# Head of the expert stage: sums of the samples behind slot 0, head 1's queries and half of its search ahead of the loop

### Which function is being tuned?

```python
x = x + (ga * ya + gb * yb) @ w_out
h = rmsnorm(x, norm_ffn)
q = (h @ wq).reshape(blk, 8, 256)                        # 8 heads
s1, s2 = q[..., :128] @ keys[:, 0], q[..., 128:] @ keys[:, 1]
sc1, i1 = lax.top_k(s1, 16); sc2, i2 = lax.top_k(s2, 16)
sc, sel = lax.top_k(all 256 sums of a sc1 and a sc2, 16)
idx = (i1 * 128 + i2)[sel]; g = softmax(sc)
x = x + sum over 8 heads x 16 of g * gelu(u[idx] @ h) * v[idx]
```

### What does the change do?

TensorE does head 1's queries behind head 0's scores, ahead of out(0, 1), and head 1's scores behind out(0, 1). The samples' sums move behind outputs 0. VectorE's search of unit 0 and of unit 1 are both `early_experts`, in two halves of eight experts, written as generators: out(0, 1) and the samples' gate come between the halves of unit 0, and the first half of unit 1 runs ahead of the loop. The second half of unit 1 runs from turn 5. The two copies move into turns 0 and 1, out(2, 1) and out(3, 1) to turns 2 and 3, the samples' sums to 4, the norm to 7 and 10. Steps for rows, head 2's queries and head 2's scores go from 8, 9, 10, 12, 13, 15 to 11, 12, 13, 14, 15, 17; ScalarE's turn for all of them is n+2. The search of unit 2 begins in turn 19 instead of 18, and has four steps a turn instead of three. The accumulation banks of the slots' sums change. Counts of semaphores follow.

```diff
@@ -62,7 +62,7 @@
 SLOTS = len(SLOT)
 TILE_FIRST = (0, P, 2 * P)
 TILE_LAST = (P - 1, 2 * P - 1, SLOTS - 1)
-SUM_BANK = (4, 6, 4)
+SUM_BANK = ((5, 6), (7, 4), (5, 6))
 
 
 LATE_HEADS = TOPK * (P_HEADS - 3) + 9
@@ -77,12 +77,12 @@
 
 def projection_steps():
 
-    steps = {0: [("queries", 1, 0, 0, P)], 1: [("queries", 1, 1, 0, P)], 2: [("scores", 1, (0,))]}
+    steps = {}
     for first in range(3):
-        steps[8 + first] = [("rows", first)]
+        steps[11 + first] = [("rows", first)]
     for hh in range(2, P_HEADS):
         begun = TOPK * (hh - 2) - (2 if hh == P_HEADS - 1 else 0)
-        at = (2, 6, 10) if hh > 2 else (12, 13, 15)
+        at = (2, 6, 10) if hh > 2 else (14, 15, 17)
         steps[begun + at[0]] = [("queries", hh, 0, 0, TOKENS)]
         steps[begun + at[1]] = [("queries", hh, 1, 0, TOKENS)]
         steps[begun + at[2]] = [("scores", hh, (0, 1))]
...
@@ -1128,19 +1128,27 @@
             queries(0, 0, 0, P)
             queries(0, 1, 0, P)
             scores(0, (0,))
+            queries(1, 0, 0, P)
+            queries(1, 1, 0, P)
             out(0, 1)
+            scores(1, (0,))
             sample_mla()
             out(1, 1)
             pe.wait_ge(sem("mixed"), since("mixed") + 2)
             out_samples(0)
             out_samples(1)
             out(2, 1)
-            pe.wait_ge(sem("aux_free"), since("aux_free") + 4 + marks["sums"])
-            for half in range(2):
-                b = aux.fill()
-                aux.filled(pe.matmul(ps[0:SAMPLES, b, :], cst("sel8"), hp[2][:, half * 512:(half + 1) * 512], start=True, stop=True))
             out(3, 1)
             marks["x", 1] = aux.n
+
+            def samples_summed():
+
+                pe.wait_ge(sem("aux_free"), since("aux_free") + 4 + marks["sums"])
+                for half in range(2):
+                    b = aux.fill()
+                    assert b not in SUM_BANK[0]
+                    aux.filled(pe.matmul(ps[0:SAMPLES, b, :], cst("sel8"), hp[2][:, half * 512:(half + 1) * 512], start=True, stop=True))
+                marks["x", 2] = aux.n
...
@@ -1213,6 +1221,8 @@
 
             for n in range(SLOTS):
                 outputs(n)
+                if n == 0:
+                    samples_summed()
                 for step in STEPS.get(n, ()):
                     if step[0] == "queries":
                         queries(*step[1:])
...
@@ -1714,24 +1724,30 @@
             b = aux.read()
             aux.emptied(dve.tensor_copy(ht[:, 0:4, 0:P], ps[:, b, :].rearrange("p (c t) -> p c t", c=4)))
 
-            def first_rows(k, wide):
+            def eight_rows(u, k, wide):
 
                 eight = slice(8 * k, 8 * k + 8)
                 split = lambda ap: ap.rearrange("p (s i) -> p s i", s=2)[:, :, eight]
                 dve.tensor_scalar(iw[:, 8 * k:8 * k + 8], ctopi[:, eight], 4 if wide == TOPK else 3, None, ALU.logical_shift_right)
                 then(dve.tensor_scalar(iw[:, TOPK + 8 * k:TOPK + 8 * k + 8], ctopi[:, eight], wide - 1, None, ALU.bitwise_and))
+                yield
                 then(dve.tensor_copy(split(sel), split(iw)))
+                yield
                 picks = hot[:, 256:256 + 16 * wide].rearrange("p (s i j) -> p s i j", s=2, j=wide)
                 then(dve.tensor_tensor(picks, bc(split(sel), 3, wide), bc(bc(cst("iota")[:, 0:wide], 1, 8), 1, 2), ALU.is_equal))
+                yield
                 then(dve.tensor_tensor(picks, picks, bc(topf.rearrange("p (s j) -> p s j", s=2)[:, :, 0:wide], 2, 8), ALU.mult))
+                yield
                 then(dve.tensor_reduce(split(sel), picks, AX.X, ALU.add))
-                dve.scalar_tensor_tensor(out=idx[:, 8 * k:8 * k + 8], in0=sel[:, 8 * k:8 * k + 8], scalar=float(N_KEYS),
+                yield
+                at = TOPK * u + 8 * k
+                dve.scalar_tensor_tensor(out=idx[:, at:at + 8], in0=sel[:, 8 * k:8 * k + 8], scalar=float(N_KEYS),
                                          in1=sel[:, TOPK + 8 * k:TOPK + 8 * k + 8], op0=ALU.mult, op1=ALU.add).then_inc(sem("idx_ready"), 1)
 
-            def first_experts():
-
-                dve.wait_ge(sem("scores_out"), since("scores_out") + SCORES_AT[0, 0])
-                halves = [keysc[:, 0, 0, half, :] for half in range(2)]
+            def early_experts(u):
+
+                dve.wait_ge(sem("scores_out"), since("scores_out") + SCORES_AT[u, 0])
+                halves = [keysc[:, u, 0, half, :] for half in range(2)]
                 grid = lambda ap, n: ap.rearrange("p (i j) -> p i j", i=n)
                 for k in range(2):
                     at = [slice(TOPK * half + 8 * k, TOPK * half + 8 * k + 8) for half in range(2)]
...
@@ -1739,24 +1755,31 @@
                     for half in range(2):
                         last = dve.max(top[:, at[half]], halves[half])
                     then(last)
+                    yield
                     for half in range(2):
                         last = dve.max_index(topi[:, at[half]], top[:, at[half]], halves[half])
                     then(last)
+                    yield
                     dve.tensor_scalar(topf[:, at[0]], topi[:, at[0]], layer_off[:, 1:2], None, ALU.add)
                     dve.tensor_copy(topf[:, at[1]], topi[:, at[1]])
                     sums = cand[:, 0:n * n]
                     then(dve.tensor_tensor(grid(sums, n), bc(top[:, 0:n], 2, n), bc(top[:, TOPK:TOPK + n], 1, n), ALU.add))
                     if k == 1:
                         then(dve.match_replace(sums, ctop[:, 0:8], sums, -3e38))
+                    yield
                     eight = slice(8 * k, 8 * k + 8)
                     then(dve.max(ctop[:, eight], sums))
+                    yield
                     then(dve.max_index(ctopi[:, eight], ctop[:, eight], sums))
-                    first_rows(k, n)
+                    yield
+                    yield from eight_rows(u, k, n)
+                    yield
                     if k == 0:
                         for half in range(2):
                             last = dve.match_replace(halves[half], top[:, at[half]], halves[half], -3e38)
                         then(last)
-                dve.tensor_scalar(wexp[:, 0:TOPK], ctop, ctop[:, 0:1], None, ALU.subtract).then_inc(sem("experts_shifted"), 1)
+                        yield "first found"
+                dve.tensor_scalar(wexp[:, TOPK * u:TOPK * u + TOPK], ctop, ctop[:, 0:1], None, ALU.subtract).then_inc(sem("experts_shifted"), 1)
 
             def best_experts(u):
 
...
+            for said in early_experts(0):
+                if said == "first found":
+                    out(0, 1)
+                    sample_gated()
             out(1, 1)
-            ahead = best_experts(1)
-            for half in range(2):
-                copy4(hp[2][:, half * 512:(half + 1) * 512])
+            ahead = early_experts(1)
+            for said in ahead:
+                if said == "first found":
+                    break
 
             def late_tiles(n):
 
-                if n == 2:
-                    out(2, 1)
-                elif n == 3:
+                if n < 2:
+                    copy4(hp[2][:, n * 512:(n + 1) * 512])
+                elif n < 4:
+                    out(n, 1)
+                elif n == 4:
                     for half in range(2):
                         b = aux.read()
                         xs = x[0:SAMPLES, 2, half * 512:(half + 1) * 512]
                         aux.emptied(dve.tensor_tensor(xs, xs, ps[0:SAMPLES, b, :], ALU.add))
-                elif n == 4:
-                    out(3, 1)
-                elif n == 6:
+                elif n == 7:
                     px_mean(1, slice(46, 48))
-                elif n == 7:
+                elif n == 10:
                     px_rows((1, 2))
                 elif n == 40:
 
@@ -1907,7 +1932,7 @@
                     inputs(n)
                 if j == 0:
                     weights(u)
-                for _ in range(0 if n < 7 or n in (TOPK, TOPK + 1) else 4 if n < 12 else 3):
+                for _ in range(0 if n < 5 or TOPK <= n < TOPK + 3 else 4 if n < 2 * TOPK else 3):
                     next(ahead, None)
                 late_tiles(n)
                 if n == SAMPLE_QUERIES:
@@ -2230,12 +2255,15 @@
             queries_out(0, 0, 0, P)
             queries_out(0, 1, 0, P)
             scores_out(0, (0,))
+            queries_out(1, 0, 0, P)
+            queries_out(1, 1, 0, P)
+            scores_out(1, (0,))
             exponents(0)
 
             def late_tiles(n):
 
                 if n == 5:
-                    act.wait_ge(sem("aux_free"), since("aux_free") + 4 + marks["x", 1])
+                    act.wait_ge(sem("aux_free"), since("aux_free") + 4 + marks["x", 2])
                     squares(hp[1], x[:, 1, :], st[:, 46:47])
                     squares(hp[2], x[:, 2, :], st[:, 47:48], "px1_squares")
                 elif n == 6:
...
@@ -2269,7 +2297,7 @@
                         squares(h[t], x[:, t, :], ss[:, t:t + 1], f"next{t}_squares")
```

(37 more changed lines are left out.)

### What did one profiled run look like?

The page is one execution under the profiler, slowest core; times in us unless marked ns, Lnnn a source line. Parts: engine busy times, 40 slices in busy tenths (PEclk is TensorE's granted clock), DMA queues, the critical chain, the costliest instruction groups (busy, mean ns, idle before and its releaser), DMA issues. The chain is left out here.

```text
span 2097.5 us, 29681 instructions
## 1 busy us (share of the span) xinstructions
PE 1662.4 (79%) x10874; PEld 839.5 (40%) x10874; DVE 1446.4 (69%) x3630; ACT 489.6 (23%) x1422; POOL 676.2 (32%) x614
## 2 busy tenths in 40 slices
PE   7999999878787666666699999998787776666665
PEld 6888677433333111111178876764332321111110
DVE  3557544778778878778736565347887888787787
ACT  2346211211211221111222543112112112111112
POOL 0011000354544454444300110014444454444442
PEclk9999999887887676666799999998887876666667
DMA  5568897999999999999954688978999999999997
GB/s 181 189 205 302 302 393 279 351 397 421 415 421 421 405 421 421 420 417 412 383 175 155 215 323 293 389 288 351 405 417 416 417 420 409 421 421 418 417 415 319
DMA packets 136004, 746.76 MB, mean 356 GB/s; under 512 B 16692, under 2 KB 17309, under 8 KB 57763
## 3 DMA queue, kind: packets, MB, share of 16 engines
q0 software_dynamic: 84416, 587.50, 68.8%
q1 hardware_dynamic: 51442, 157.37, 20.9%
HBM read 733.48 MB, written 11.52 MB: 355 GB/s over the span
## 5 line engine op out<-in xcount | busy, mean ns | idle before, releaser
L1195 PE MATMUL ps<-arena 64*64 64x512 f32 x4096 | 750.6, 832 | 371.0 <-DVE arena L1852 369.4
L2506 POOL DMA_INDIRECT arena<-in_peer_uv,arena x528 | 628.3, 1190 | 777.4 <-PE ps L1195 619.5
L1843 DVE CUSTOM_DVE_ANT_0 arena<-arena,h 128x1024 f32<-128x1024 f32 x512 | 627.1, 1225 | 216.0 <-DMA arena<-in_peer_uv,arena 208.9
L1195 PEld LDWEIGHTS ps<-arena 64*64 64x64 f32 x4096 | 140.8, 166 | 919.0 <-DVE arena L1852 864.8
L530 PE MATMUL ps<-ht_tok,wring 128*128 128x264 f32 (+1 forms) x1472 | 346.8, 395 | 4.2 <-DMA wring<-in_w_in 2.8
L2228 ACT ACTIVATE arena<-arena 128x1 f32<-128x1 f32 x528 | 105.2, 203 | 969.9 <-DVE arena L1843 968.3
L530 PEld LDWEIGHTS ps<-ht_tok,wring 128*128 128x128 f32 x1472 | 281.2, 194 | 68.8 <-issue 15.8
L1852 DVE TENSOR_SCALAR arena<-consts,arena 128x64 f32<-128x64 f32 (+1 forms) x528 | 164.6, 312 | 38.8 <-ACT arena L2228 35.3
L530 PE MATMUL ps<-arena,wring 128*128 128x264 f32 x256 | 63.9, 393 | 3.2 <-DVE arena L1522 3.2
L530 PE MATMUL ps<-ht_tok,arena 128*128 128x264 f32 (+2 forms) x280 | 60.4, 373 | 1.4 <-DVE ht_tok L1715 1.4
L530 PE MATMUL ps<-arena,gate 128*128 128x256 f32 x256 | 59.1, 383 | 0.0
(11 more groups left out here) (388 smaller groups left out, 1738.2 us busy)
## 6 DMA issues: line engine op xcount, KB each, us to landing
arena<-in_pages SPq DMA_DIRECT2D x256, 272.0 KB, 6.2
wring<-in_w_in SPq DMA_DIRECT2D x36, 1024.0 KB, 5.1
arena<-in_peer_uv,arena POOLq DMA_INDIRECT x528, 12.5
h<-in_state_ssm POOLq DMA_DIRECT2D x16, 512.0 KB, 6.4
out<-h POOLq DMA_DIRECT2D x16, 512.0 KB, 6.1
wring<-in_w_ssm_proj SPq DMA_DIRECT2D x8, 1024.0 KB, 11.4
arena<-in_w_out SPq DMA_DIRECT2D x8, 1024.0 KB, 8.7
arena<-in_peer_wq SPq DMA_DIRECT2D x6, 1024.0 KB, 10.6
```

The costliest lines, as they stand in the source:

```text
L1195: last = pe.matmul(ps[to:to + 64, SUM_BANK[t] + i, :], diag[rows, n % DIAGS, 0:64], ring[rows, HOME[n % RING], cols], start=n in TILE_FIRS ...
L1843: dve.tensor_tensor_reduce(ring[:, HOME[k], 0:D_MODEL], ring[:, HOME[k], 0:D_MODEL], tokens, 1.0, 0.0, ALU.mult, ALU.add, dots[:, column(n ...
L2506: pool.indirect_dma_start(ring[:, HOME[k], :], None, table, bass.IndirectOffsetOnAxis(ap=idx[:, TOPK * u + j:TOPK * u + j + 1], axis=0)).t ...
```

### What were the times without the change?

| | |
|---|---|
| runs | 2105.01, 2106.80, 2101.08 us; median 2105.01 |
| profiled execution | 2099.31 us, span 2097.5 us |
| granted TensorE clock | 0.823 of full |
| busy | TensorE 1662.4 us (79%), VectorE 1446.4 (69%), ScalarE 489.6 (23%), GpSimd 676.2 (32%) |
| bytes | 746.76 MB, of them 587.50 MB by GpSimd's queue |
| gathers (L2506) | 528, from issue to landing 12.5 us |

### What was predicted before the run?

The stream of 264 gathers of 1 MB was taken to bound each layer's second part. VectorE's lateness at slot 24 costs 6.2 us a layer, 12.4 in all, put on the median 2105.0: 2117, range 2100 to 2127.

### Did it help?

Change in run time: +0.36%.

The changed kernel takes 2110.59 us (median of 8 runs, 2107.74 to 2115.18), the kernel before 2103.63 (8 runs, 2098.9 to 2106.8). The ratio is 1.0036 [1.0025, 1.0048]: 7.0 us slower, where the forecast had 12.4, from 2105.0, the median of the three runs of before known then, to 2117. The profiled execution of after took 2109.09 us (span 2107.1), 9.8 us above that of before.

The account below looks back on a forecast made before the run.

Parts of the forecast that it names:

- Start: First turns, TensorE and VectorE: split search costs 9.9 us for 9.1, with new waits; turn 12 at 408.7, now 408.39.
- rival 2: Samples' sums at half clock after TensorE idles; turn 4's wait grows 2.7 us; 8.8 us a layer, 2122; chance 0.17.
- The length of head 2's chain: Outputs 11 to scores take 24.8 us, outputs at 1.99 each; head 2's search starts at 436.1, 8 us later.
- rival 1: TensorE's clock is up in outputs 11 to 14, at 1.09 us each: 2.6 us a layer, 2110; chance 0.2.
- rival 3: Head 2's lateness stays inside the gather ring if its chain takes 17 us or less: faster, 2098.5; chance 0.13.
- From turn 24 to the stream: VectorE's turn 24 starts 6.6 us late, at 450.7, and the gather stream loses 6.2 us a layer.
- Table loads: ScalarE around turns 7 and 8: gelu 7 stands behind two table loads, 3 us, of which VectorE sees about 1.9.

Follow-up runs that it names:

- e4: Changed kernel with unit 0's search whole again, ahead of out(0, 1) and the samples' gate: 2100.36 us, ratio 0.9996.
- e11: Changed kernel with unit 0's search whole and three search steps a turn for unit 2 from turn 12: 2098.83 us, ratio 0.9985.
- e3: Kernel before with only unit 1's search split into two halves inside the loop: 2101.03 us, ratio 1.0000.
- e6: Changed kernel with three search steps a turn for unit 2 from turn 12, instead of four: 2104.59 us, ratio 1.0000.
- e7: e1 with unread products added on TensorE behind outputs 4 to 7 to keep it busy: 2105.63 us, ratio 1.0025.
- e1: Changed kernel with rows, head 2's queries and scores, norm and unit 2's search start at their earlier steps: 2111.05 us, ratio 1.0044.
- e8: Changed kernel with unread TensorE products added behind outputs 5 to 10 and 19 to 21: 2112.02 us, ratio 1.0050.

### Why the prediction came out as it did

The sign was right and the size too large: 12.4 us forecast, 7.0 measured. The direction came partly by luck: the term that carried the whole forecast, a chain of 25.4 us for head 2, did not occur, and the way over head 3's second query product cost time in its place. By its steps:

- **Start.** Gather 4 at q + 19.8 (forecast 20.5), slot 0's input at 24.8 (25.2), gather 8 at 34.4 (34.4), turn 5 at 37.7 (37.2), turn 12 at 56.1 (57.0), gather 16 at 54.0 without an index wait (53 to 55). VectorE idled 4.0 us between the halves; the forecast wrote 4.5, though 361.5 to 366.3 is 4.8. Most of these steps held within a us (gather 7 left 1.2 us sooner than forecast); what was not seen is their weight. The forecast let the start lead nowhere ("VectorE is no sooner anywhere") and laid the whole loss on head 2's steps. e4 and e11 show that the interleave costs 4.0 us at turn 12 in three of their four layers (2.1 in the other, where the sums took 2.83 us), and that without it the rest of the change is level with before.
- **Sums at half clock (rival 2).** The mechanism happened, 3.53 us behind an idle of 4.16, but outputs 1 to 3 were back at full clock, so turn 5 came 0.5 us behind the forecast and not 2.7. In e11, with 1.84 us of idle, the sums took 1.88 us. But idle alone does not tell the level: behind the same 2.44 us of idle the samples' product took 3.67 us in layer 0 of e3 and 5.35 in its layer 1.
- **The length of head 2's chain: the step that failed.** Priced at 24.8 us to the scores, 25.4 from outputs 11 to the search, with outputs 11 to 14 at 1.99. Measured 20.4 in both layers of after, with outputs 11 to 14 at 1.09: rival 1, which the forecast held to be the less likely, as the rows of before were at half clock. Rival 1 priced 3.6 of the 5.0 us, and rival 3's floor of 21.5 us without the scores was too high: each of the two query products took 3.83 us, and two of the transposes 1.59 and the third 1.09. That rival 1's 2110 is the measured time is in part luck: it was 5.2 us above the median of before known then, and measured were 7.0. The forecast's own term was a real one, layer 0 of e6 has 25.3 us, though its sum counts 0.6 us twice (428.13 is the start of the search, not the end of the scores). The Trainium skill (TensorE: Matmul & The Clock Gate, Part 1) has the level follow how busy the array has been, and the same section warns that one kernel can show a different number of slow matmuls from run to run. The rows of e7 beside those of e1 agree with the first, and the two layers of e6, in one execution, show the like of the second. A stretch of e1 does not go with the first alone: from 411.47 to 423.83 TensorE was busy without a gap and the granted clock stayed at 0.50.
- **From turn 24 to the stream.** The forecast passed a late turn 24 on one to one. With the short chain turn 20 began 1.1 and 0.9 us sooner than before and turn 24 was 0.2 and 0.5 us late in the two layers, though rival 1 had it 3.0 late; and the stream still lost 2.0 and 2.3. Turns 20 to 23 took 12.2 us, as priced for four steps, but the price was put on VectorE alone. What passed it on was outputs 22, which need turn 23 and not turn 24, and head 3's second query product behind them, in layer 0 1.0 us later and 1.06 us longer at a lower clock, with outputs 23 and gather 31 behind it. e6 shows the one part, with fewer steps, and e8 the other, with a full clock at that product. So rival 1's 2.6 us a layer is near the 2.0 to 2.3 measured, but by another way.
- **Table loads.** Two behind the mean were forecast, with 1.9 us on VectorE; there was one, and 0.65. From the end of the root at 402.29 to gelu at 403.61 it is 1.32 us, load included. The Trainium skill (ScalarE: Activation LUTs, What ACT_TABLE_LOAD costs) gives about 2.66 for a switch; the measurement does not agree, and it decides.

### What carries over to other kernels?

Before something is made ready sooner, look at what its consumer does at that moment: TensorE was not at the samples' product until 17.55 us behind head 0's queries, so a gate at 14.1 or at 15.5 was the same, and the waits that bought it went into the loop. Denser side work on one engine can reach its own goal sooner (unit 2's index by 1.4 us) and still cost, when the loop's next turn, and a long product behind it, waits for that engine. The longest wait in a profile is not the bound: gather 16 leaving 6 to 8 us sooner changed nothing while a later gather's release stayed where it was.

### What was not expected of the hardware?

The same instructions, in two layers of one execution, ran at either level of TensorE's clock: head 2's chain took 20.4 us in layer 0 of e11 and 25.3 in layer 1, and in e6 it was the other way round. In e11 that is 3.7 us at gather 31 (95.5 and 99.2). It would go with the spread of e11's runs, 2093.25 to 2110.31, against 2107.74 to 2115.18 for after, whose profile shows the full clock in both layers; that the spread comes from it was not shown, since only one execution of each kernel is profiled. What decides the level was not found either. In e1 TensorE had no recorded idle from 411.47 to 423.83, and its outputs and transposes stayed at half clock till head 2's first query product.
